# The four pieces of x issued on ACT's queue instead of SyncE's

## The chip, the cores and the metric

The kernel is one program on all eight NeuronCores of a Trainium2 chip, in one launch. Every core computes its own 64 of the 512 positions, from inputs that were laid out for it. The time is the device time of the slowest core, in microseconds. The kernel before took 526.56 us as the median of three runs (524.4, 526.56 and 543.54).

## The reference, cut to what matters

A trunk of two decoder layers over x (1 x 512 x 1024, float32):

```
h = x
layer 0: hn = rmsnorm(h) * gain; proj = hn @ ev_w_in      # q, k, v of 8 FoX and 8 stick-breaking heads, 8 gate columns
         h += concat(fox_attention, stick_breaking_attention) @ ev_w_out
layer 1: hn = rmsnorm(h) * gain; proj = hn @ od_w_in      # 16 query heads, 4 kv heads, rotary, window 128, sinks
         h += sliding_window_attention @ od_w_out
each layer: h += (silu(n @ w_gate) * (n @ w_up)) @ w_down,  n = rmsnorm(h)
            h += sigmoid(rmsnorm(h) @ ple_w_gate) * (p[i] @ ple_w_proj)
out = rmsnorm(h)
```

Only the start of layer 0 touches the change: the values of the first head group (256 columns) and the 8 forget gates, `hn @ w` for 264 columns, and the mean squares of x over its 1024 features. The norm's factor is put in afterwards, the gain is multiplied into x or into the weights.

## The kernel before, in words

**Tiling.** x comes transposed: 1024 features are 8 row blocks (`kt`) of 128 partitions, each 512 positions wide. `x_win` holds all 8 blocks; it is loaded in four pieces of two blocks, 512 KB each, every piece with its own semaphore `x_in[i]`. The weights come as a stream of 102 chunks of 256 columns. Chunk 0 is `w_first`, 264 columns wide (values of the first group and the gates), loaded in two halves of four row blocks, 528 KB each, with the semaphores `w0_in`. The chunks from 1 on are 1,024 KB each and go round a ring of slots: `load(n)` waits until the chunk that held the slot before has been used. Chunks 1 to 3 find their slots empty. Chunk 4 takes the place of `w_first` and waits for the first values.

**The queues.** All transfers are issued by SyncE, in the order of the code: the gains (28 KB), `w_first` half 0, x pieces 0 and 1, `w_first` half 1, x pieces 2 and 3, chunks 1 to 3, the masks and the small inputs, chunks 4 to 9, and so on. Nothing waits ahead of chunk 4, so up to there SyncE issues as fast as it can. ACT begins with a load of its function table (L695), then waits for the gains.

**The opening on each engine.** ACT goes through the 8 row blocks: it waits for the piece, rounds x times gain to `xw_hi` (L700) and squares x into `sq_win` (L701). Then it splits chunks 1 and 2 (`split_hi`, L669), and copies the values and gates out of PSUM as they become ready. DVE scales `w_first` half 0 by the gains (L1043), then for each piece writes the rest `xw_lo` (L1054) and adds up the squares (L1048); behind the first piece it scales half 1. It ends with the low part of chunk 1 (L994). TensorE runs `project_first_v` (L1508 to L1520): for each row block it waits for the scaled half and for the piece of x, and multiplies raw x with the scaled weights for the four groups of 128 positions, in float32 (L1516). Ahead of the last row block it takes the sums of squares (L1468), for which DVE's last addition has to be there. After it comes the k projection from chunk 1 (L1443 to L1445), from which on everything is ordered by TensorE, with short waits for the other engines. GpSimd builds constants, then takes the root factor of the mean squares (L541).

Of the kernel before, what the change touches and what calls it, by code (L numbers as in the profile page):

```python
# [69 lines left out]
def is_raw(n):  # L70

    return n >= N_K1 or n in (0, N_EMB[1])


def splits(n):

    return sum(not is_raw(k) for k in range(n + 1))
# [45 lines left out]
def raw_slot(n):  # L123
    return RAW_SLOT[n]


def raw_before(n):

    for k in range(n - 1, -1, -1):
        if raw_slot(k) == raw_slot(n):  # L130
            return k
    return None
# [7 lines left out]
def hybrid_trunk(nc, t):  # L140
# [3 lines left out]
    def at(name, shape, dt, kb):  # L144
        return nc.alloc_sbuf_tensor_at(name, shape, dt, offset=base + int(kb * KB))
# [52 lines left out]
    x_win = at("x_win", [P, KT, SEQ], F32, 141)  # L198
# [68 lines left out]
    with ExitStack() as ctx:  # L267
        def sem(name):
            return ctx.enter_context(nc.semaphore(name))
# [21 lines left out]
        x_in = [sem(f"x_in_{i}") for i in range(4)]  # L291
# [76 lines left out]
        def used(n):  # L368

            for g, n0 in enumerate(GROUP_CHUNK):  # L370
                if n == n0:
                    return v_ready, 4 * g + 4
                if n in (n0 + 1, n0 + 2):
                    return qk_ready, 4 * g + n - n0 + 2
            if n == N_K1:
                return k1_ready, 1
            if n == N_V1:
                return v1_ready, 2
            if n in N_EMB:
                return (e_ready[0], KT) if n == N_EMB[0] else (e_ready[1], 1)  # L380
            i = 0 if n < N_K1 else 1
            if i == 0 and N_DOWN[0] <= n < N_GATE[0] - 2:
                return down_used[0], n - N_DOWN[0] + 1
            if i == 1 and N_DOWN[1] <= n < N_GATE[1]:

                return down_used[1], n - N_DOWN[1] + (2 if n == N_GATE[1] - 1 else 1)
            if i == 1:
                starts = ((N_GATE[1], K_GATE), (N_FFN[1], K_FFN), (N_OUT[1], K_OUT), (N_Q1, 0))
                n0, k0 = next(s for s in starts if n >= s[0])
                return nat_ready, k0 + n - n0 + 1  # L390
            if n < N_FFN[0]:
                return delta_ready, DELTA[V_MIX[0]] + 2 * (n - N_OUT[0]) + 2
            if n < N_DOWN[0]:
                c, up = divmod(n - N_FFN[0], 2)
                return (u_ready if up else g_ready), c + 1
            if n < N_GATE[0]:
                return delta_ready, DELTA[V_FFN[0]] + KT
            return pg_ready, 2 * (n - N_GATE[0]) + 2
# [18 lines left out]
        def piece_bank(*piece):  # L417
            return PIECE_BANK[PIECES.index(piece)]
# [12 lines left out]
        @block.sync  # L431
        def _(sp):
            def load(n):
                before, slot = raw_before(n), raw_slot(n)
                if before is not None and is_raw(before):

                    sp.wait_ge(*used(before))
                elif before is not None:

                    sp.wait_ge(w_lo_done, splits(before))  # L440
                elif slot in WINDOW_SLOT:

                    sp.wait_ge(qk_ready, 16)
                    sp.wait_ge(v_ready, 16)
                    if slot == 10:
                        sp.wait_ge(pv_ready, PAIRS)
                elif slot in HID_SLOT:

                    sp.wait_ge(*{11: (down_used[0], 5), 12: (down_used[0], 8), 13: (delta_ready, 2 * KT)}[slot])
                elif slot in HOME_SLOT:  # L450

                    sp.wait_ge(*used(HOME_CHUNK[slot]))
                elif slot == SLOT_EMB:

                    sp.wait_ge(d_done[0], KT)
                    sp.wait_ge(pg_ready, KT)
                elif slot == SLOT_P:

                    sp.wait_ge(ssq_ready, 4)
                    sp.wait_ge(sum_done, 4 * KT)  # L460
                elif slot == SLOT_O:

                    sp.wait_ge(pv1_ready, NKV)
                elif n >= N_LATER:

                    sp.wait_ge(pv_ready, PAIRS)
                    sp.wait_ge(o_lo_done, PAIRS)
                sp.dma_start(w_raw[raw_slot(n)][:, :], t["w"][n - 1]).then_inc(slot_in[raw_slot(n)], 16)

            def load_x(i):  # L470
                sp.dma_start(x_win[:, 2 * i:2 * i + 2, :], t["x"][:, 2 * i:2 * i + 2, :]).then_inc(x_in[i], 16)

            def load_first(half):
                kts = slice(4 * half, 4 * half + 4)
                sp.dma_start(w_first[:, kts, :], t["w_first"][:, kts, :]).then_inc(w0_in[half], 16)

            sp.dma_start(gains[:, :], t["gains"]).then_inc(gains_in, 16)
            load_first(0)
            load_x(0)
            load_x(1)  # L480
            load_first(1)
            load_x(2)
            load_x(3)
            load(1)
            load(2)
            load(3)
            sp.dma_start(sb_mask_f[:, :, :], t["sb_mask"]).then_inc(mask_in[0], 16)
            sp.dma_start(fox_mask_f[:, :, :], t["fox_mask"]).then_inc(mask_in[1], 16)
            sp.dma_start(swa_mask_f[:, :], t["swa_mask"]).then_inc(mask_in[2], 16)
            sp.dma_start(pos_i[:, :], t["pos"]).then_inc(pos_in, 16)  # L490
            sp.dma_start(inv_freq, t["inv_freq"]).then_inc(freq_in, 16)
            sp.dma_start(gate_bias, t["bias"]).then_inc(bias_in, 16)
            sp.dma_start(valid[:, :], t["valid"]).then_inc(valid_in, 16)
            sp.dma_start(sinks, t["sinks"]).then_inc(sinks_in, 16)
            for i in L:
                sp.dma_start(ple_in[i][:, :, :], t[f"p{i}"]).then_inc(p_in[i], 16)
            for n in range(4, 10):
                load(n)

            sp.wait_ge(gate_step, 4)  # L500
            sp.dma_start(f_dram, gate_cum[:, :]).then_inc(f_out, 16)
            sp.wait_ge(f_out, 16)
            for f in range(NFOX):
                sp.dma_start(f_keys[:, f, :], f_dram[f:f + 1, :].broadcast_to([P, SEQ])).then_inc(f_in, 16)
            for n in range(10, N_ALL):
                load(n)
            for half in range(2):
                sp.wait_ge(res_done, half + 1)
                sp.dma_start(t["out"][:, 4 * half:4 * half + 4, :], result[:, 4 * half:4 * half + 4, :]).then_inc(out_sem, 16)
            sp.wait_ge(out_sem, 32)  # L510
# [148 lines left out]
        def _(act):  # L659
# [28 lines left out]
            def keep_v(g, b):  # L688
# [3 lines left out]
                    act.activation(gate_nat[:, b, :], ps[:, piece_bank("v", 0, b), CW:FCW], ACT.Copy, scale=r_col[:, b:b + 1])  # L692
                act.activation(v_nat[:, g % 2, b, :], ps[:, piece_bank("v", g, b), 0:CW], ACT.Copy, scale=r_col[:, b:b + 1]).then_inc(v_done, 1)

            act.preload_act_table_set("natural_log_exp_and_others")  # L695

            act.wait_ge(gains_in, 16)
# [1331 lines left out]
```

## Time and profile before

| | |
|---|---|
| median of 3 runs | 526.56 us |
| the profiled execution's own time | 524.33 us |
| its span on core 4, the slowest | 522.6 us |
| busy: TensorE, DVE, ACT, GpSimd | 95%, 54%, 50%, 19% |
| HBM read | 112.61 MB, 216 GB/s over the span |

The span runs from the first to the last instruction of a core, and the time of the execution is 1.7 us more than that of core 4. Times in the rows below are counted from the start of the span. In a chain of waits each row is work, or a wait for a transfer, that the end of the program hangs on. A busy share of TensorE counts each product from its first column to a modelled end, so neighbours overlap.

### The profile page before, as it was taken

How to read it: one execution, taken by the hardware profiler on the slowest of the kernel's cores; microseconds unless marked ns; L12 is line 12 of the kernel's file. 1: busy time of each engine (PE TensorE's matmuls, PEld its weight loads, DVE VectorE, ACT ScalarE, POOL GpSimd, SP SyncE). 2: the span in 40 equal slices, each digit the busy share in tenths (PEclk: the TensorE clock that was granted, in tenths of full speed). 3: DMA queues.
4: the chain of work that ended last, by engine and by line, in shares of the span. 5: the costliest groups of instructions: out<-in, count | busy, mean ns of one | idle time of the engine just before them, and what ended most of it. 6: DMA issues, size and time to landing. Idle time of an engine off the chain costs nothing.

```text
span 522.6 us, 8978 instructions; the slowest of 8 cores (518.1 to 522.6 us)
## 1 busy us (share of the span) xinstructions
PE 495.4 (95%) x3658; PEld 431.7 (83%) x3658; DVE 284.2 (54%) x461; ACT 259.3 (50%) x461; POOL 100.0 (19%) x120
## 2 busy tenths in 40 slices
PE   2989999999999988999999999999899989999995
PEld 2878898997897888899999999999797767777354
DVE  2856625447645748588878787556662351111013
ACT  3748718534434557666665555445462352222031
POOL 1030000000000118134354543002563000111000
PEclk9999999999999999799999999999799979999998
DMA  8982540600500459998686776889259999999970
GB/s 222 337 274 84 198 126 6 237 1 0 206 38 2 161 179 309 329 280 251 206 252 211 248 235 224 260 260 297 89 179 327 343 337 348 343 339 311 333 281 21
DMA packets 18232, 113.46 MB, mean 217 GB/s; under 512 B 2432, under 2 KB 3200, under 8 KB 5264
## 3 DMA queue, kind: packets, MB, share of 16 engines
q1 hardware_dynamic: 18192, 112.89, 66.0%
q8 instruction: 29, 0.48, 0.4%
q14 instruction: 11, 0.09, 0.1%
HBM read 112.61 MB, written 0.28 MB: 216 GB/s over the span
## 4 chain that ended last, share of the span: by engine, by line
PE 90%; DVE 5%; issue 2%; DMA 1%; ACT 1%; SPq 0%; POOLq 0%; POOL 0%; DVEq 0%; ACTq 0%
PE ps L1597 24%; PE ps L1608 15%; PE ps L1598 11%; PE ps L1563 3%; PE ps L1516 3%; PE ps L1443 3%; PE ps L1444 3%; PE ps L1445 3%; PE ps L1454 2%; PE ps L1499 2%; PE ps L1455 2%; PE ps L1456 2%; PE ps L1585 2%; DMA x_win<-in_x 1%; PE ps L1549 1%
## 5 line engine op out<-in xcount | busy, mean ns | idle before, releaser
L994 DVE TENSOR_TENSOR w_lo<-w_raw,w_hi 128x1024 fp32r<-128x1024 f32 x106 | 143.4, 1390 | 35.2 <-ACT w_hi L669 35.2
L669 ACT ACTIVATE w_hi<-w_raw 128x1024 fp32r<-128x1024 f32 x106 | 106.5, 1050 | 29.9 <-PE ps L1598 23.7
L1597 PE MATMUL ps<-x_two,w_hi 128*128 128x384 f32 x352 | 103.5, 367 | 1.7 <-issue 1.7
L1598 PE MATMUL ps<-x_two,w_lo 128*128 128x192 f32 x352 | 89.3, 254 | 0.0
L1597 PEld LDWEIGHTS ps<-x_two,w_hi 128*128 128x128 f32 x352 | 67.7, 192 | 2.7 <-issue 2.7
L1598 PEld LDWEIGHTS ps<-x_two,w_lo 128*128 128x128 f32 x352 | 68.8, 195 | 0.0
L1608 PE MATMUL ps<-w_raw,x 128*64 128x256 f32 x416 | 50.0, 381 | 0.2 <-DVE x L1368 0.2
L1597 PE MATMUL ps<-hid_two,w_hi 128*128 128x384 f32 x176 | 50.1, 359 | 0.0
L1598 PE MATMUL ps<-hid_two,w_lo 128*128 128x192 f32 x176 | 44.1, 250 | 0.0
L607 POOL TENSOR_TENSOR g_buf<-g_buf,r_tok 128x384 f32<-128x384 f32 (+1 forms) x22 | 25.6, 1164 | 75.4 <-ACT g_buf L854 38.3
L1608 PEld LDWEIGHTS ps<-w_raw,x 128*64 128x64 f32 x416 | 28.6, 137 | 11.5 <-DVE x L1368 0.6
L912 ACT ACTIVATE y_nat<-ps 128x256 f32<-128x256 f32 x34 | 13.1, 384 | 48.1 <-PE ps L1608 48.1
L1598 PEld LDWEIGHTS ps<-hid_two,w_lo 128*128 128x128 f32 x176 | 33.6, 191 | 0.0
L1597 PEld LDWEIGHTS ps<-hid_two,w_hi 128*128 128x128 f32 x176 | 33.1, 188 | 0.0
L838 ACT ACTIVATE low<-ps 128x384 f32<-128x384 f32 x22 | 10.8, 491 | 36.2 <-PE ps L1598 36.0
L597 POOL CAST p_two<-ple_in 128x384 fp32r<-128x384 f32 x1 | 0.5, 503 | 146.9 <-PE ps L1549 146.9
L747 ACT ACTIVATE weight_t<-ps 128x768 f32<-128x768 f32 x16 | 13.0, 810 | 31.4 <-PE ps L1563 20.4
L1454 PE MATMUL ps<-w_hi,xw 128*128 128x256 f32 x96 | 28.1, 293 | 0.0
L1455 PE MATMUL ps<-w_lo,xw 128*128 128x256 f32 x96 | 27.1, 283 | 0.0
L1456 PE MATMUL ps<-w_hi,xw 128*128 128x256 f32 x96 | 27.1, 283 | 0.0
L1516 PE MATMUL ps<-w_first,x_win 128*128 128x264 f32 x64 | 17.0, 430 | 9.5 <-DMA x_win<-in_x 9.5
L1443 PE MATMUL ps<-xw,w_hi 128*128 128x512 f32 x64 | 25.7, 402 | 0.0
(230 smaller groups left out, 1009.7 us busy)
## 6 DMA issues: line engine op xcount, KB each, us to landing
w_raw<-in_w SPq DMA_DIRECT2D x101, 1024.0 KB, 9.6
x_win<-in_x SPq DMA_DIRECT2D x4, 512.0 KB, 10.1
f_keys<-forget_cumsum SPq DMA_DIRECT2D x8, 256.0 KB, 5.3
w_first<-in_w_first SPq DMA_DIRECT2D x2, 528.0 KB, 7.1
fox_mask_f<-in_fox_mask SPq DMA_DIRECT2D x1, 512.0 KB, 19.3
sb_mask_f<-in_sb_mask SPq DMA_DIRECT2D x1, 384.0 KB, 18.7
out<-result SPq DMA_DIRECT2D x2, 128.0 KB, 1.8
ple_in<-in_p SPq DMA_DIRECT2D x1, 192.0 KB, 14.2
```

The source lines that it names most:

```text
L607: pool.tensor_tensor(g[:, c % 2, :, :], g[:, c % 2, :, :], r_two, ALU.mult).then_inc(gr_done[i], 1)
L669: act.activation(w_hi[split_slot(n)][:, HALF_CHUNK[e]], w_raw[raw_slot(n)][:, HALF_CHUNK[e]], ACT.Copy).then_inc(w_hi_done, 1)
L994: ins = dve.tensor_tensor(w_lo[split_slot(n)][:, cs], w_raw[raw_slot(n)][:, cs], w_hi[split_slot(n)][:, cs].bitcast(F32), ALU.subtract)
L1443: pe.matmul(outp, wh, hi(kt), start=first and a == 0, stop=False, skip_group_check=True)
L1444: pe.matmul(outp, wl, hi(kt), start=False, stop=False, skip_group_check=True)
L1454: pe.matmul(outp, hi[:, kt, t0:t0 + width], wh, start=kt == 0, stop=False)
L1455: pe.matmul(outp, hi[:, kt, t0:t0 + width], wl, start=False, stop=False)
L1456: ins = pe.matmul(outp, lo[:, kt, t0:t0 + width], wh, start=False, stop=kt == KT - 1)
L1516: ins = pe.matmul(ps[:, piece_bank("v", 0, b), 0:FCW], x_win[:, kt, b * P:(b + 1) * P], w_first[:, kt, :], start=kt == 0, stop=kt == KT - 1)
L1597: pe.matmul(outp, w_hi[split_slot(n)][:, c0:c0 + P], both.rearrange("q e n -> q (e n)"), start=first and a == 0, stop=False, skip_group_ch ...
L1598: ins = pe.matmul(outp[:, 0:KEPT], w_lo[split_slot(n)][:, c0:c0 + P], both[:, 0, :], start=False, stop=last and a == len(kts) - 1, skip_gr ...
L1608: ins = pe.matmul(ps[OWN * side:OWN * (side + 1), bank, 0:width], x(kt), w_raw[raw_slot(n)][:, c0:c0 + width], start=first and a < 2, stop ...
```

## The change

The four transfers of x are the same, with the same pieces, destinations and semaphores. They are issued by ACT now, in a row, ahead of its table load, and so on ACT's own queue. SyncE's list is what it was without them: gains, both halves of `w_first`, chunks 1 to 3, and what follows. No wait is added or removed on any engine.

```
--- before.py
+++ after.py
@@ -467,20 +467,13 @@
                     sp.wait_ge(o_lo_done, PAIRS)
                 sp.dma_start(w_raw[raw_slot(n)][:, :], t["w"][n - 1]).then_inc(slot_in[raw_slot(n)], 16)
 
-            def load_x(i):
-                sp.dma_start(x_win[:, 2 * i:2 * i + 2, :], t["x"][:, 2 * i:2 * i + 2, :]).then_inc(x_in[i], 16)
-
             def load_first(half):
                 kts = slice(4 * half, 4 * half + 4)
                 sp.dma_start(w_first[:, kts, :], t["w_first"][:, kts, :]).then_inc(w0_in[half], 16)
 
             sp.dma_start(gains[:, :], t["gains"]).then_inc(gains_in, 16)
             load_first(0)
-            load_x(0)
-            load_x(1)
             load_first(1)
-            load_x(2)
-            load_x(3)
             load(1)
             load(2)
             load(3)
@@ -692,6 +685,11 @@
                     act.activation(gate_nat[:, b, :], ps[:, piece_bank("v", 0, b), CW:FCW], ACT.Copy, scale=r_col[:, b:b + 1])
                 act.activation(v_nat[:, g % 2, b, :], ps[:, piece_bank("v", g, b), 0:CW], ACT.Copy, scale=r_col[:, b:b + 1]).then_inc(v_done, 1)
 
+            def load_x(i):
+                act.dma_start(x_win[:, 2 * i:2 * i + 2, :], t["x"][:, 2 * i:2 * i + 2, :]).then_inc(x_in[i], 16)
+
+            for i in range(4):
+                load_x(i)
             act.preload_act_table_set("natural_log_exp_and_others")
 
             act.wait_ge(gains_in, 16)
```

## Rows read from the trace of the kernel before

**Rows 1.** The page: the chain by engine; a group: busy us, mean ns | idle before.
```profile
PE 90%; DVE 5%; issue 2%; DMA 1%; ACT 1%; SPq 0%; POOLq 0%; POOL 0%; DVEq 0%; ACTq 0%
...
L994 DVE TENSOR_TENSOR w_lo<-w_raw,w_hi 128x1024 fp32r<-128x1024 f32 x106 | 143.4, 1390 | 35.2 <-ACT w_hi L669 35.2
```

**Rows 2.** Chain of waits, core 4, 0 to 60 us: start, duration, what.
```profile
1.70 7.68 DMA x_win<-in_x
...
9.51 14.93 PE ps L1516 x56
...
25.23 1.89 PE ps L1516 x8
```

**Rows 3.** Timeline, core 4, 0 to 40 us: start, duration, instruction, [idle before, releaser].
```profile
0.79 1.28 ACT L695 ACT_TABLE_LOAD   x1 [0.79 <-PEq L2024]
...
1.23 0.42 SPq L475 DMA_DIRECT2D w_first<-in_w_first  x1
...
1.70 0.90 SPq L471 DMA_DIRECT2D x_win<-in_x  x2
...
3.11 1.96 SPq L471 DMA_DIRECT2D x_win<-in_x  x2
...
5.64 1.26 DVE L1043 TENSOR_TENSOR w_first<-w_first,gains 128x1056 f32<-128x1056 f32 x1 [5.64 <-DMA w_first<-in_w_first]
...
9.46 0.72 ACT L700 ACTIVATE xw<-x_win,gains 128x512 fp32r<-128x512 f32 x1 [7.39 <-DMA x_win<-in_x]
...
17.05 0.71 ACT L700 ACTIVATE xw<-x_win,gains 128x512 fp32r<-128x512 f32 x1
...
20.42 1.41 DVE L1048 TENSOR_TENSOR sq_win<-sq_win 128x512 f32<-128x512 f32 x2
```

**Rows 4.** Timelines of other cores: cores 3, 5 (DVE), then 3, 6, 5 (TensorE).
```profile
8.08 1.26 DVE L1043 TENSOR_TENSOR w_first<-w_first,gains 128x1056 f32<-128x1056 f32 x1 [8.08 <-DMA w_first<-in_w_first]
7.88 1.26 DVE L1043 TENSOR_TENSOR w_first<-w_first,gains 128x1056 f32<-128x1056 f32 x1 [7.88 <-DMA w_first<-in_w_first]
9.40 15.41 PE L1516 MATMUL ps<-w_first,x_win 128*128 128x264 f32 x56 [9.40 <-DVE w_first L1043]
9.30 14.29 PE L1516 MATMUL ps<-w_first,x_win 128*128 128x264 f32 x56 [9.30 <-DVE w_first L1043]
9.72 15.57 PE L1516 MATMUL ps<-w_first,x_win 128*128 128x264 f32 x56 [9.72 <-DMA x_win<-in_x]
```

**Rows 5.** Stretches: width, busy us (instructions) by engine, granted clock, DMA share, GB/s.
```profile
3.00:9.50 6.50, 0.00 (x0) 0.02 (x1) 1.26 (x1) 0.04 (x1) 0.74 (x3) 1.00 1.00 260
9.50:11.60 2.10, 2.09 (x5) 1.69 (x6) 1.00 (x2) 2.10 (x4) 0.00 (x0) 1.00 1.02 339
...
14.76:19.30 4.54, 4.54 (x22) 3.89 (x21) 4.47 (x8) 4.54 (x8) 0.00 (x0) 1.00 1.02 383
```

**Rows 6.** Issues of `w_first`, x and chunks 1 to 3, core 4: issue to landing.
```profile
L475 SPq DMA_DIRECT2D w_first<-in_w_first x2: 421/426/432, 1.2 to 2.6; - x2
...
DMA to landing us min/median/max: 4.3/7.1/9.8
...
L471 SPq DMA_DIRECT2D x_win<-in_x x4: 424/542/1259, 1.7 to 4.4; - x4
...
DMA to landing us min/median/max: 7.7/10.1/11.6
...
L468 SPq DMA_DIRECT2D w_raw<-in_w x3: 696/710/814, 5.1 to 6.6; - x3
...
DMA to landing us min/median/max: 13.4/15.5/18.6
```

**Rows 7.** Spans and mean granted TensorE clock of cores.
```profile
core 4: 522.6 us, clock 0.977
core 5: 521.2 us, clock 0.980
core 6: 518.1 us, clock 0.983
```

More of the change, by code:

```diff
@@ L468, in load @@
                 sp.dma_start(w_raw[raw_slot(n)][:, :], t["w"][n - 1]).then_inc(slot_in[raw_slot(n)], 16)
-            def load_x(i):
-                sp.dma_start(x_win[:, 2 * i:2 * i + 2, :], t["x"][:, 2 * i:2 * i + 2, :]).then_inc(x_in[i], 16)
             def load_first(half):
@@ L478, in _ @@
             load_first(0)
-            load_x(0)
-            load_x(1)
             load_first(1)
-            load_x(2)
-            load_x(3)
             load(1)
@@ L693, in keep_v, with load_x @@
                 act.activation(v_nat[:, g % 2, b, :], ps[:, piece_bank("v", g, b), 0:CW], ACT.Copy, scale=r_col[:, b:b + 1]).then_inc(v_done, 1)
+            def load_x(i):
+                act.dma_start(x_win[:, 2 * i:2 * i + 2, :], t["x"][:, 2 * i:2 * i + 2, :]).then_inc(x_in[i], 16)
+            for i in range(4):
+                load_x(i)
             act.preload_act_table_set("natural_log_exp_and_others")
```

## Prediction

> **What bounds the kernel now.** I began with the page of the profile: by the table above TensorE is busy 95% of the span, and the chain that ended last lies on it for 90%, so a change that leaves its work alone can gain only where TensorE waits [rows 1]. The change touches only the opening, so the next view was the chain of waits in order of time over the first 60 us [rows 2]. It opens with 7.68 us in which everything waits for the first piece of x; from 9.51 us on, TensorE works through 56 records of the first value projection (a float32 product appears as two records, so eight belong to each of the eight row blocks `kt`), the sums of squares, and the last eight records. The timeline of SyncE and of DVE and ACT beside it [rows 3] shows the order of the issues and that nothing in that stretch makes TensorE wait again: x pieces 1 to 3 and the second half of the first chunk are there before their row blocks come up. So one moment sets the opening: the later of "x piece 0 has landed" and "the first half of `w_first` has landed and DVE has scaled it".
>
> On the slowest core the halves of that pair stand far apart: the weights landed by 5.64 us and were scaled at 6.90 us, x came at 9.38. That isn't so everywhere. On cores 3 and 6 TensorE's release is put down to DVE's scaling, which on core 3 could not begin before 8.08 us; on core 5 it began at 7.88 us [rows 4]. There the weights have little or no room to come later.
>
> **The change, part by part.** (1) ACT gets four issues ahead of its table load. SyncE took 0.90 us for two of them and 1.96 us for the other two [rows 3], together 2.86 us; from 0.79 us that brings ACT to 3.65, and the table load of 1.28 us to 4.93. ACT now sits idle 7.39 us until x lands, so 4.5 us of cover are left over: cost nothing. Were each as slow as the slowest of SyncE's four (1.26 us, [rows 6]), ACT would be ready at 7.1 us, still ahead of x; only issues of over 1.9 us each would show.
>
> (2) SyncE loses those 2.86 us of issuing. `w_first` half 0 stays its second issue, at 1.23 us; half 1 moves from 2.64 to about 1.7, chunk 1 from 5.11 to about 2.3, and chunks 2 and 3, the masks and small inputs follow. Chunk 4 waits for the value projection, whose records end at 27.1 us (25.23 + 1.89, [rows 2]), and is not moved by this. Issuing earlier gives nothing by itself: the 16 DMA engines are at a share of 1.00 from 3 to 9.5 us and of 1.02 in two later stretches [rows 5].
>
> (3) x piece 0 is issued at 0.80 instead of 1.70 us, but beside the weights and no longer behind them. Together they are 1,040 KB and ended at 9.38 us when they went one after the other. If the engines share their time between the queues, the pair still ends near 9.4 us less the 0.4 us by which the first large transfer now starts sooner (0.80 against 1.23), and both members end near the end of the pair. For x piece 0 that is 9.0 us, a little earlier. For the weights it is the other way: bounds are 5.5 us (x takes nothing from them) and 9.4 us (they end where the pair ends now). I take 8.9, near the upper end, since two transfers of nearly equal size that share one resource end together.
>
> (4) After the weights DVE needs its gap of 0.11 us (landing at 5.53 = 1.23 + 4.3, start at 5.64) and 1.26 us for the scaling [rows 3, 6], and TensorE then starts within 0.06 us as on core 3. That is 8.9 + 0.11 + 1.26 + 0.06 = 10.3 us instead of 9.51: **0.8 us later**. With the bounds of (3) TensorE starts between 9.0 (x piece 0 decides, -0.5) and 10.8 us (+1.3).
>
> The Trainium skill ("DMA: Bandwidth & Descriptors", section "Issuing engines are not separate DMA queues") says that transfers issued by different engines run on the same 16 DMA engines and interleave, so issuing on two saves only the sequencer's time. By that rule the gain is bounded by the 0.9 us of earlier issue and sharing is what costs; a forecast that ignored it would let both land alone.
>
> (5) x pieces 1 to 3 now compete with `w_first` half 1 and chunks 1 to 3. Piece 3, the last, landed by 16.0 us (4.4 + 11.6) [rows 6]. By equal bytes it ends when 2,048 KB of x and as much on SyncE's queue have gone: both halves and chunk 1, which is what had gone when chunk 1 landed, 5.11 + 13.4 = 18.5 us. Who needs it? ACT starts `kt` 6 at 17.05 us and DVE ends the last sum of squares at 21.83: 4.8 us. TensorE asks for that sum at 24.4 (9.51 + 14.93), or 25.2 when it starts 0.8 us late. So piece 3 may land as late as 20.4 us; at 18.5 it costs nothing. TensorE itself asks for pieces 1, 2 and 3 with 40, 24 and 8 of the 56 records to go; at 0.236 us a record (1.89 us for the last eight) that is 15.0, 18.8 and 22.6 us, later than each could land by that account. `w_first` half 1, needed at 18.8 us, lands near its present 12.4. Chunk 1's split follows the sums on DVE, from 21.8 us on; its first half, 1.39 us [rows 1], is wanted at 27.1, so a shift of 1.5 us (18.5 for 17.05) is covered.
>
> (6) Behind TensorE's start its order is fixed, so its delay is passed on one to one, at most. What can take part of it back is the pace. The first records came slowly, 5 in a stretch of 2.10 us, against 22 in 4.54 us later, at a granted clock of 1.00 in both [rows 5]; how long that lasts differs by core: 56 records took 14.29 us on core 6 and 15.57 on core 5 [rows 4]. I cost this at nothing and put 0.7 us either way in the range.
>
> **Sum.** 0 + 0 + 0.8 + 0 = +0.8 us on the profiled execution's 524.33 us (span 522.6): 525.1. The runs shown are 524.4, 526.56 and 543.54, with 526.56 their median; the profiled one is at their low end. Around the middle of the two close ones, 525.5, I predict **526.3 us**.
>
> **Rivals.** *A, piece 3 comes too late (slower).* The packets of a chunk are twice those of x (8 KB per partition against 4). If the engines take turns by packet, x's 512 packets go beside 512 of SyncE: half 0, half 1, chunks 1 and 2. Then piece 3 lands with chunk 2, near 5.9 + 15.5 = 21.4 us, and pieces 0 and 1 hardly differ from (3). The sums of squares end at 26.2 instead of 21.8, 1.0 us after TensorE asks; with (4) that is +1.8 us, 527.3. It decides from 20.4 us on; each microsecond past it costs one, and being slower by over 2% would need a landing at 30. For it: pieces so unequal on full engines; against: one queue alone can't show how two share. The same page of the Trainium skill, "Queues, rings and completion order", states turns between queues by whole packets, which speaks for this case.
>
> *B, the two queues overlap (faster).* From 3 to 9.5 us the DMA engines moved 260 GB/s, against 383 later. If a second queue fills those gaps, x piece 0 lands with the weights at 5.5 and TensorE starts at 6.9 us, -2.6 on core 4. But cores 3 and 5 got their weights near 8 us and can't start before 9.4 and 9.2. Core 5 started at 9.72 [rows 4] and has a span of 521.2 [rows 7]; at best it comes to 520.7, 1.9 us under core 4's present 522.6, so the slowest core gains no more: 523.6. For it: the low rate; against: the engines' share of 1.00 in that very stretch.
>
> *C, no difference.* x piece 0 goes first and the weights lose only room they have (up to 8.0 us on core 4): TensorE starts within 0.3 us of now, 525.5. Also here if turns between queues are rare.
>
> **Chances.** Forecast 0.4, A 0.2, B 0.22, C 0.18. The terms give 523.6 to 527.3; the pace and the runs' own spread (1.1 each side of their middle) widen it to 522.5 to 530. About 2% is what a measurement of this kernel can tell from no change: faster by over 2% would take 10 us where the whole opening wait is 9.5, so 0.02; slower 0.03; within 0.95. The spans of the cores differ by 4.5 us at clocks of 0.977 to 0.983 [rows 7], more than any case here is worth.
>
> **What would show it.** In the changed profile: DVE's first scaling starts near 8.9 us instead of 5.64 (at 5.6 with TensorE near 7: B); TensorE's first record near 10.3 with DVE named as its releaser, not the x transfer; ACT's `kt` 6 delayed behind a wait for x; between TensorE's records 56 and 57 no wait for `sq_win` (a wait of 1 us or more: A). The forecast is wrong if TensorE starts before 9.2 us, or if ACT's issues run past 8 us.

## The result, and the profile after

The changed kernel took 528.52 us in the median of six runs (527.84 to 529.1), the kernel before 526.58 in six of its own. The ratio is 1.0053, with a 95% interval of 1.0037 to 1.0069: by it the change is 2.8 us slower (1.9 to 3.6), where +0.8 was forecast. Here and below a ratio leaves out runs in which the cores of a die ran at a lower clock, which happened to every kernel; where I name single times of a kernel, such runs are left out too. The profiled execution took 527.84 us.

The spans and granted clocks of three cores; core 7 is now the slowest (answers to [rows 7]):

```profile
core 4: 522.2 us, clock 0.983
...
core 6: 521.1 us, clock 0.983
core 7: 526.1 us, clock 0.977
```

The chain of waits of core 7 in order of time, 0 to 60 us (start, duration, what; answers to [rows 2]):

```profile
1.23 10.29 DMA w_first<-in_w_first
11.63 1.27 DVE w_first L1041
12.94 15.05 PE ps L1514 x56
...
28.78 1.89 PE ps L1514 x8
```

The 7.68 us wait for x has given way to one of 10.29 us for the first half of `w_first`, with DVE's scaling behind it. TensorE starts at 12.94 us, 3.4 later than core 4 did before and 3.8 later than core 7 itself, which had started at 9.15. The 56 records behind it take 15.05 us, within the spread of before (14.29 to 15.73). Behind its first record of the k projection (30.31 us) core 7 needs 495.8 us to its end, as core 4 did before behind its own at 26.76: the whole difference between the two slowest cores arises in the opening.

The timeline of the same core (start, duration, instruction, [idle before, releaser]; answers to [rows 3]):

```profile
0.80 2.74 ACTq L689 DMA_DIRECT2D x_win<-in_x  x4
...
1.23 0.89 SPq L472 DMA_DIRECT2D w_first<-in_w_first  x2
...
3.57 1.28 ACT L693 ACT_TABLE_LOAD   x1 [3.57 <-issue]
...
7.21 0.72 ACT L698 ACTIVATE xw<-x_win,gains 128x512 fp32r<-128x512 f32 x1 [2.36 <-DMA x_win<-in_x]
...
12.12 0.72 ACT L698 ACTIVATE xw<-x_win,gains 128x512 fp32r<-128x512 f32 x1 [2.54 <-DMA x_win<-in_x]
...
21.18 0.72 ACT L698 ACTIVATE xw<-x_win,gains 128x512 fp32r<-128x512 f32 x1 [4.03 <-DMA x_win<-in_x]
...
23.73 1.41 DVE L1046 TENSOR_TENSOR sq_win<-sq_win 128x512 f32<-128x512 f32 x2
...
27.83 0.95 PE L1466 MATMUL ps<-ones,sq_win 128*128 128x1 f32 x8
```

ACT's four issues and its table load end at 4.85 us, as forecast. x piece 0 is there at 7.2 us, 2 us sooner than before. Piece 1 is usable only at 12.1 us, half a microsecond behind the weights, and piece 3 at 21.2, after a wait of 4 us. DVE ends the sums of squares at 25.1 us; TensorE comes for them at 27.8 and doesn't wait.

What became of the weights is told by the packets that each queue moved. The transfers of core 7, cut to 3 to 5, 5 to 7, 7 to 9 and 9 to 11.5 us (q10 is ACT's queue, q1 SyncE's; packets, MB, share of the 16 engines):

```profile
q10 hardware_dynamic: 77, 0.30, 82.7%
q1 hardware_dynamic: 40, 0.02, 5.4%
...
q10 hardware_dynamic: 76, 0.26, 50.7%
q1 hardware_dynamic: 58, 0.24, 48.9%
...
q1 hardware_dynamic: 70, 0.27, 56.7%
q10 hardware_dynamic: 70, 0.27, 52.6%
...
q1 hardware_dynamic: 80, 0.29, 46.9%
q10 hardware_dynamic: 86, 0.31, 40.3%
```

From 5 us on the two queues move packets in similar numbers. Before that SyncE's queue is busy with something tiny: 40 packets, 0.02 MB, beside 77 packets and 0.30 MB of x. Those are mostly the gains, 28 KB in 128 packets of 224 bytes, of which many had gone earlier: from 2 to 3 us SyncE's queue moved 105 packets and ACT's 27. So the turns aren't strictly one for one while the packets are tiny; counted from the start the queues stand at 148 and 104 packets by 5 us, 206 and 180 by 7, 276 and 250 by 9. The landings of the gains, `w_first` and x on this core (answers of the kind of [rows 6]; first the gains before, then all three after):

```profile
L477 SPq DMA_DIRECT2D gains<-in_gains x1: 372/372/372, 0.8 to 0.8; - x1
...
DMA to landing us min/median/max: 2.0/2.0/2.0
...
L474 SPq DMA_DIRECT2D gains<-in_gains x1: 377/377/377, 0.8 to 0.8; - x1
...
DMA to landing us min/median/max: 4.4/4.4/4.4
...
L472 SPq DMA_DIRECT2D w_first<-in_w_first x2: 419/420/422, 1.2 to 1.7; - x2
...
DMA to landing us min/median/max: 10.3/11.5/12.6
...
L689 ACTq DMA_DIRECT2D x_win<-in_x x4: 413/450/1339, 0.8 to 2.2; - x4
...
DMA to landing us min/median/max: 6.3/11.9/19.0
```

My theory 1 came from these rows: the two queues get turns packet by packet, about one for one, whatever a packet's size. Every transfer here is 128 rows of one packet each, 8 for each of 16 engines on average. So transfers pair off by their place in the queues: gains with x piece 0, half 0 with piece 1, half 1 with piece 2, chunk 1 with piece 3. Half 0 has lost not one piece's worth of time but two. The landings bear this out on every core: half 0 lands 0.2 to 0.7 us ahead of piece 1, half 1 0.3 to 1.6 us ahead of piece 2, chunk 1 0.5 to 1.7 us ahead of piece 3 (only the gains, at 0.6 to 3.1 us ahead of piece 0, lie looser), while in the kernel before piece 1 landed 1.3 to 2.9 us behind piece 0. Turns by whole transfers would have kept such a distance between half 0 and piece 1. The rivals left: sharing by bytes; a second queue that is slow in itself (core 7 moved 225 GB/s from 3 to 9.5 us, core 4 before 260, core 7 before 245); and the late piece 3 as the real cost.

### The profile page after: what moved, and what is told of

Read it like the earlier page. It is cut to its first block, busy times and chain, and to the rows that moved or that the text cites. A ratio compares the mean times of both kernels' runs of the same rounds, so it can differ in the third digit from the quotient of the medians.

```text
span 526.1 us, 8978 instructions; the slowest of 8 cores (521.1 to 526.1 us)
## 1 busy us (share of the span) xinstructions
PE 495.4 (94%) x3658; PEld 431.7 (82%) x3658; DVE 284.2 (54%) x461; ACT 259.4 (49%) x461; POOL 100.2 (19%) x120
## 4 chain that ended last, share of the span: by engine, by line
PE 89%; DVE 5%; issue 2%; DMA 2%; ACT 1%; POOLq 0%; POOL 0%; DVEq 0%; SPq 0%; ACTq 0%
PE ps L1595 24%; PE ps L1606 15%; PE ps L1596 11%; PE ps L1561 3%; PE ps L1514 3%; PE ps L1441 3%; PE ps L1442 3%; PE ps L1443 3%; PE ps L1452 2%; PE ps L1497 2%; PE ps L1453 2%; PE ps L1454 2%; PE ps L1583 2%; DMA w_first<-in_w_first 2%; PE ps L1547 1%
## 5 line engine op out<-in xcount | busy, mean ns | idle before, releaser
L662 ACT ACTIVATE w_hi<-w_raw 128x1024 fp32r<-128x1024 f32 x106 | 106.4, 1050 | 29.8 <-PE ps L1596 23.5
L600 POOL TENSOR_TENSOR g_buf<-g_buf,r_tok 128x384 f32<-128x384 f32 (+1 forms) x22 | 25.6, 1164 | 75.4 <-ACT g_buf L852 38.3
L1606 PEld LDWEIGHTS ps<-w_raw,x 128*64 128x64 f32 x416 | 28.6, 137 | 11.5 <-DVE x L1366 0.6
L1514 PE MATMUL ps<-w_first,x_win 128*128 128x264 f32 x64 | 17.1, 432 | 12.9 <-DVE w_first L1041 12.9
L836 ACT ACTIVATE low<-ps 128x384 f32<-128x384 f32 x22 | 10.8, 491 | 36.3 <-PE ps L1596 36.2
L745 ACT ACTIVATE weight_t<-ps 128x768 f32<-128x768 f32 x16 | 12.9, 809 | 31.1 <-PE ps L1561 20.4
L1514 PEld LDWEIGHTS ps<-w_first,x_win 128*128 128x128 f32 x64 | 13.6, 216 | 15.6 <-DVE w_first L1041 12.9
## 6 DMA issues: line engine op xcount, KB each, us to landing
w_first<-in_w_first SPq DMA_DIRECT2D x2, 528.0 KB, 11.5
```

What stands on the lines that cost most here:

```text
L600: pool.tensor_tensor(g[:, c % 2, :, :], g[:, c % 2, :, :], r_two, ALU.mult).then_inc(gr_done[i], 1)
L662: act.activation(w_hi[split_slot(n)][:, HALF_CHUNK[e]], w_raw[raw_slot(n)][:, HALF_CHUNK[e]], ACT.Copy).then_inc(w_hi_done, 1)
L1514: ins = pe.matmul(ps[:, piece_bank("v", 0, b), 0:FCW], x_win[:, kt, b * P:(b + 1) * P], w_first[:, kt, :], start=kt == 0, stop=kt == KT - 1)
L1606: ins = pe.matmul(ps[OWN * side:OWN * (side + 1), bank, 0:width], x(kt), w_raw[raw_slot(n)][:, c0:c0 + width], start=first and a < 2, stop ...
```

## The experiments

Means over the eight cores of the profiled execution, in us from the start of each span. "x 0" is ACT's first use of x, "half 0" the start of DVE's first scaling, "block 6" ACT's start on row block 6, "first k" TensorE's first record of the k projection.

| kernel | x 0 | half 0 | TensorE starts | block 6 | first k | ratio to before (95%) |
|---|---|---|---|---|---|---|
| before | 9.24 | 6.91 | 9.30 | 17.5 | 26.8 | |
| changed | 6.30 | 11.30 | 12.61 | 20.8 | 29.8 | 1.0053 (1.0037 to 1.0069) |
| gains on ACT | 11.49 | 6.20 | 11.53 | 25.6 | 32.9 | 1.016 (1.0099 to 1.022) |
| gains on ACT, chunks wait | 10.82 | 6.41 | 10.87 | 17.8 | 28.2 | |
| gains twice | 6.16 | 12.68 | 13.99 | 17.4 | 31.4 | 1.0078 (1.0052 to 1.0105) |
| chunks wait | 6.37 | 10.91 | 12.22 | 16.4 | 29.8 | 1.0048 (1.0028 to 1.0068) |
| chunks wait, half packets | 9.20 | 8.89 | 10.20 | 17.8 | 27.8 | |
| x 0 alone on ACT, second time | 6.21 | 8.40 | 9.71 | 16.7 | 26.7 | 1.0013 (0.9997 to 1.0028) |
| one queue, landing order | 6.56 | 11.31 | 12.62 | 19.7 | 29.9 | |
| the same, second time | 6.86 | 11.56 | 12.87 | 19.7 | 29.9 | 1.0076 (1.0059 to 1.0093) |
| quarters, second time | 7.93 | 5.50 | 7.98 | 17.7 | 25.6 | 0.997 (0.9958 to 0.9982) |

**The gains on ACT's queue.**

```
-            sp.dma_start(gains[:, :], t["gains"]).then_inc(gains_in, 16)
...
+            act.dma_start(gains[:, :], t["gains"]).then_inc(gains_in, 16)
             for i in range(4):
                 load_x(i)
```

> The gains are issued by ACT ahead of the four x pieces, so SyncE's queue begins with w_first half 0; everything else as in the changed kernel. Theory 1 (the engines take turns between the two queues packet by packet, whatever a packet's size, so the 128 small packets of the gains, 28 KB, hold up SyncE's queue for as long as a whole 512 KB piece of x): half 0 now takes turns with the gains and lands by 5 to 7 us instead of 10.5 to 12.4; x piece 0 takes turns with half 1 and lands between 9 and 11.5 us; TensorE starts at 9.2 to 11.6 us, released by x, against 11.8 to 13.7 in the changed kernel; ratio to the kernel before 1.000 to 1.004. Theory 2 (shares by bytes, the whole delay comes from x and the weights being served together): moving 28 KB changes nothing, half 0 lands near 11.5, TensorE starts near 12.9 us, ratio 1.005.

The order of the steps came as theory 1 has it, with TensorE's start at 9.6 to 12.9 us partly later than forecast; the sum did not. Core 5 of this kernel, its slowest (timeline):

```profile
6.82 1.26 DVE L1041 TENSOR_TENSOR w_first<-w_first,gains 128x1056 f32<-128x1056 f32 x1 [6.82 <-DMA gains<-in_gains]
...
11.25 12.81 PE L1514 MATMUL ps<-w_first,x_win 128*128 128x264 f32 x48 [11.25 <-DMA x_win<-in_x]
...
26.50 0.72 ACT L698 ACTIVATE xw<-x_win,gains 128x512 fp32r<-128x512 f32 x1 [3.98 <-DMA x_win<-in_x]
...
26.61 2.02 PE L1514 MATMUL ps<-w_first,x_win 128*128 128x264 f32 x8 [2.55 <-DMA x_win<-in_x]
30.61 1.02 PE L1466 MATMUL ps<-ones,sq_win 128*128 128x1 f32 x8 [1.98 <-DVE sq_win L1046]
31.50 3.36 PE L1514 MATMUL ps<-w_first,x_win 128*128 128x264 f32 x8
```

28 KB moved from one queue to the other turned the pairs round: half 0 is early (on this core the gains land after it) and x piece 0 late, with TensorE waiting for x again. Sharing by bytes can't do that. What I had left out is that the later x pieces are moved back too: ACT's list has become one transfer longer and SyncE's one shorter. Piece 3 now pairs with chunk 3, two chunks later than in the changed kernel (on core 0 they land at 26.6 and 26.3 us, on core 5 at 26.5 and 25.3), and TensorE waits 2.55 us for it and 1.98 for the sums. Then the last eight records take 3.36 us in this row. The stretches of the same core (width, busy us of TensorE, weight loads, DVE, ACT and GpSimd, granted clock, DMA share, GB/s):

```profile
28.00:30.00 2.00, 0.63 (x3) 0.19 (x1) 1.58 (x4) 2.00 (x4) 0.00 (x0) 1.00 0.24 76
30.00:32.00 2.00, 1.39 (x10) 1.38 (x11) 2.00 (x3) 2.00 (x3) 0.00 (x0) 1.00 0.00 0
32.00:34.00 2.00, 2.00 (x6) 1.56 (x5) 0.81 (x2) 1.06 (x3) 1.02 (x1) 0.51 0.04 8
```

TensorE was busy 0.63 and 1.39 us of two stretches of 2 us, and in the next its granted clock was 0.51, the lower of its two levels. So the k projection begins on this core, the slowest, at 34.3 us, against 26.8 on the slowest core of before (core 4): 7.5 of the 7.6 us between their spans of 530.2 and 522.6. They are made up of 1.7 us of later start, the two waits and 1.3 us of the lower clock (3.36 against the 2.03 that these records take on other cores). The late squares are the mechanism of my rival A, but the time, 531.88 to 534.08 us, lies far beyond its 527.3, since piece 3 landed at 24.7 to 26.6 us and not at 21.4.

**The same, with the chunks held back until x has landed.**

```
             load_first(1)
+            sp.wait_ge(x_in[3], 16)
             load(1)
```

> The kernel with the gains issued by ACT ahead of x, in which SyncE also holds chunk 1 and all behind it back until x piece 3 has landed. The run with the gains on ACT alone was slower than forecast (1.016); there x piece 3 landed at 24.7 to 26.6 us and TensorE waited at row block 6 and again for the sums of squares, about 2 us each. Theory 1 (these waits come from the chunks that take turns with x, one more than in the changed kernel): x piece 3 lands by 17 us, both waits are gone, TensorE starts where it did (9.6 to 12.9 us, released by x) and the ratio falls to 1.001 to 1.005. Rival (something else of issuing the gains on ACT costs the rest): the ratio stays at 1.010 or more.

Block 6 starts at 17.8 instead of 25.6 us, both waits of TensorE are gone on all eight cores, and three runs took 526.83, 527.54 and 528.38 us instead of 531.88 to 534.08. No comparable run of the kernel before stands beside them, so there is no ratio; the middle one is 0.2 to 0.7% above its 524.0 to 526.7 elsewhere. The waits came from the chunks beside x (two more than in the changed kernel, not one as I had written). Beyond TensorE's start at 10.87 us these runs show no cost of the gains on ACT.

**The gains loaded twice.**

```
             sp.dma_start(gains[:, :], t["gains"]).then_inc(gains_in, 16)
+            sp.dma_start(gains_copy[:, :], t["gains"]).then_inc(copy_in, 16)
             load_first(0)
```

> The changed kernel with the gains loaded a second time, into an unused 28 KB, between the first load and w_first half 0 on SyncE's queue. Theory 1 (turns by packet): 8 more small packets for each engine let x piece 1 pass as well, so half 0 lands with x piece 2, at 13.5 to 15.5 us instead of 10.5 to 12.4, and TensorE starts 2.5 to 3.5 us later than in the changed kernel (15 to 16.5 us); ratio to the kernel before 1.009 to 1.013. Theory 2 (shares by bytes): 28 KB more at over 200 GB/s are 0.1 us, and one issue 0.4 us; ratio 1.005 to 1.006.

Another 28 KB on SyncE's queue put the weights back by 1.4 us in the mean, where bytes allow 0.1 and the issue 0.4. Core 5 (timeline):

```profile
12.49 1.26 DVE L1045 TENSOR_TENSOR w_first<-w_first,gains 128x1056 f32<-128x1056 f32 x1 [12.49 <-DMA w_first<-in_w_first]
...
13.80 15.31 PE L1518 MATMUL ps<-w_first,x_win 128*128 128x264 f32 x56 [13.80 <-DVE w_first L1045]
```

On this core half 0 landed just ahead of x piece 2, for which ACT waited until 12.72 us: the pairing is theory 1's. The size isn't. I had expected 2.5 to 3.5 us and took the landing of piece 2 from the changed kernel, where two large pairs stand ahead of its end. Here one of the two is the tiny copy with piece 1, and beside it piece 1 landed at 7.6 to 9.2 us, against 10.6 to 12.6 beside half 0. The ratio of 1.0078 lies below my 1.009, with an interval that reaches it.

**The chunks held back, in the changed kernel.**

> The changed kernel, but SyncE waits until x piece 3 has landed before it issues chunk 1 and all that follows, so x pieces 2 and 3 have no chunk beside them. Theory 1: the cost lies in half 0 alone, which is ahead of the chunks; it lands at 10.5 to 12.4 us as in the changed kernel, x piece 3 lands near 16 instead of 18 to 21 us, TensorE starts as late as in the changed kernel and the ratio stays 1.003 to 1.007. Rival (the late x piece 3 and ACT's wait of 4 us for it carry the cost): the ratio falls to 1.000 to 1.002.

Block 6 starts 4.4 us earlier (16.4 for 20.8) and the ratio stays: 1.0048 against 1.0053. The late piece 3 costs the changed kernel nothing that can be measured here. TensorE's start moves by 0.4 us only, and the k projection begins at the same 29.8.

**Half the packet size.** The same kernel, and x issued by row blocks (the waits on `x_in` ask for 32 instead of 16):

```
             def load_x(i):
-                act.dma_start(x_win[:, 2 * i:2 * i + 2, :], t["x"][:, 2 * i:2 * i + 2, :]).then_inc(x_in[i], 16)
+                for kt in (2 * i, 2 * i + 1):
+                    act.dma_start(x_win[:, kt:kt + 1, :], t["x"][:, kt:kt + 1, :]).then_inc(x_in[i], 16)
```

> Like the run in which SyncE holds chunk 1 back until x has landed, but each x piece is issued as two transfers of one row block each, with 2 KB for a partition instead of 4, so the same bytes of x come in twice as many packets. Theory 1 (turns by packet): half 0 of w_first has now only one row block ahead of it and one beside it, 512 KB of x instead of 1,024, and lands together with x piece 0 at 8.5 to 9.8 us instead of 9.7 to 12.2; x piece 0 lands later than before (8.5 to 9.8 instead of 5.4 to 7.2); TensorE starts at 10 to 11.2 us; ratio 1.001 to 1.003. Theory 2 (turns by bytes or by transfer, whatever the packets): half 0 lands as in the other run, mean start of TensorE 12.2 us, ratio 1.004 to 1.006.

Transfers of core 0, from 5 to 7 us (queue: packets, MB, share):

```profile
q1 hardware_dynamic: 85, 0.35, 64.0%
q10 hardware_dynamic: 83, 0.16, 33.6%
```

Packets are still equal in number, and the bytes now stand 2 to 1 for the weights. Half 0 is ready at 8.9 instead of 10.9 us and x piece 0 at 9.2 instead of 6.4: they land together, on each core within 0.2 to 0.8 us, which is what my prediction had assumed for the changed kernel. Sharing by bytes would have left half 0 where it was. Turns by whole transfers would have moved it too; against them speak the landings in the changed kernel. TensorE starts at 10.20 us, and my forecast for that case was 10.3. Two runs took 525.01 and 526.98 us.

**Piece 0 alone on ACT.**

```
-            for i in range(4):
-                load_x(i)
+            load_x(0)
```

Pieces 1 to 3 go back to their places on SyncE's queue.

> Only x piece 0 is issued by ACT; pieces 1 to 3 stay on SyncE's queue where they were in the kernel before. Theory 1: x piece 0 takes turns with the gains and lands at 4 to 7 us; half 0 of w_first then has the engines to itself and lands at 8 to 9.4 us, when the two together had landed before; TensorE starts at 9.4 to 10.8 us, released by DVE's scaling; ratio to the kernel before 1.000 to 1.003. Theory 2 (by bytes): x piece 0 and half 0 both land near 9 us, same ratio, but x piece 0 is not early. Theory 3 (a second queue in itself slows the transfers, 225 GB/s against 260 from 3 to 9.5 us): half 0 still lands beyond 10 us, ratio 1.004 or more.

> Only x piece 0 on ACT again, for a ratio. In its first run TensorE's mean start was 10.05 us, 0.74 later than in the kernel before, released by DVE's scaling: ratio 1.000 to 1.003.

In the second run x piece 0 was used from 6.2 us on average, half 0 was scaled from 8.4 instead of 6.9, and TensorE started at 9.71 (8.4 to 10.8); the ratio is 1.0013, with an interval that holds 1. The first run gave 524.71 and 524.93 us. An ACT queue of one piece, beside the gains, takes one transfer's time from the weights, and they have about that much to give. Most of the changed kernel's loss comes from pieces 1 to 3.

**No second queue, but the order in which the changed kernel's transfers landed.**

```
             sp.dma_start(gains[:, :], t["gains"]).then_inc(gains_in, 16)
-            load_first(0)
             load_x(0)
             load_x(1)
-            load_first(1)
+            load_first(0)
             load_x(2)
-            load_x(3)
+            load_first(1)
             load(1)
+            load_x(3)
```

> No second queue at all: SyncE issues everything, in the order in which the changed kernel's transfers landed (gains, x pieces 0 and 1, w_first half 0, x piece 2, half 1, chunk 1, x piece 3, chunks 2 and 3). Theory 1 (the two queues take turns by packet, which does no more than put half 0 of w_first behind x pieces 0 and 1; the second queue has no cost or gain of its own): half 0 lands at 10.5 to 12.4 us, TensorE starts at 11.8 to 13.7 us released by DVE's scaling, ratio to the kernel before 1.003 to 1.007, as in the changed kernel. Rival (the second queue in itself makes transfers slower, 225 GB/s against 260 from 3 to 9.5 us): half 0 lands a microsecond or more earlier than in the changed kernel, near 10, ratio 1.001 to 1.003.

> The one queue in the landing order of the changed kernel again, for a ratio. In its first run TensorE's mean start was 12.62 us, against 12.61 in the changed kernel, so theory 1 (order alone, no cost of a second queue) says a ratio of 1.004 to 1.007; the rival says 1.003 or less.

TensorE's mean start is 12.62 and 12.87 us, against 12.61 in the changed kernel, and core 7 of the first run reads like core 7 above (timeline):

```profile
11.68 1.26 DVE L1043 TENSOR_TENSOR w_first<-w_first,gains 128x1056 f32<-128x1056 f32 x1 [11.68 <-DMA w_first<-in_w_first]
...
12.99 14.98 PE L1516 MATMUL ps<-w_first,x_win 128*128 128x264 f32 x56 [12.99 <-DVE w_first L1043]
```

This one queue moved 211 GB/s from 3 to 9.5 us on that core. Over all eight cores the mean is 247 GB/s before, 239 in the changed kernel and 239 here, so the lower rate of the changed kernel isn't the second queue's either. The ratio of 1.0076 is a little above what I had expected, and its interval overlaps that of the changed kernel; the first run gave 527.71 and 527.88 us. As far as these runs can tell them apart, the change is a reordering of transfers and nothing else.

**Quarters, on one queue.** If the order is all that counts, what comes first should be no larger than TensorE's first two row blocks need. `w_first` is loaded and scaled in quarters, with four semaphores, and DVE scales quarter i + 1 behind x piece i:

```
             load_first(0)
             load_x(0)
+            load_first(1)
             load_x(1)
-            load_first(1)
+            load_first(2)
+            load_first(3)
             load_x(2)
             load_x(3)
```

> An attempt at a faster kernel, on the one queue of the kernel before: w_first is loaded and scaled in four quarters of two row blocks, in the order gains, quarter 0, x piece 0, quarter 1, x piece 1, quarters 2 and 3, x pieces 2 and 3. TensorE needs 804 KB instead of 1,068 KB for its first row block, so x piece 0 should land 264 KB earlier: at 260 GB/s 1.0 us, near 8.3 us, and quarter 0 with its half as long scaling well before. TensorE starts at 8.0 to 8.7 us, ratio 0.997 to 0.999, if the pace behind the start stays the same; if the later row blocks then wait for x or for DVE, no gain.

> The quarters of w_first again, for a ratio: the first time the kernel before had no close run beside it. There TensorE started at 6.9 to 9.0 us (mean 7.96, against 9.31 in the kernel before) and waited 0.35 to 0.89 us for the sums of squares on four cores. So 1.35 us earlier, less up to 0.9 where the sums are late: ratio 0.997 to 0.999.

Core 4 of the second run (timeline):

```profile
7.12 14.88 PE L1518 MATMUL ps<-w_first,x_win 128*128 128x264 f32 x56 [7.12 <-DMA x_win<-in_x]
...
22.89 1.02 PE L1470 MATMUL ps<-ones,sq_win 128*128 128x1 f32 x8 [0.89 <-DVE sq_win L1050]
```

TensorE starts at 7.98 us on average, 1.3 earlier than before, and the ratio is 0.997 (0.9958 to 0.9982): 1.6 us faster than the kernel before, and faster than the changed one. The first run gave 7.96 us, and times of 523.53 and 523.79. On this core 0.89 us of the gain went back into a wait for the sums of squares, which is the next limit.

## Why the prediction was wrong

**What held.** The opening is set by the later of "x piece 0" and "half 0, scaled"; the change turned the order of the two; TensorE's releaser became DVE; the delay was passed on nearly one to one (start +3.3 us, first k +3.0, time +2.8). ACT's issues and table load were covered: 4.85 us on core 7 for the forecast 4.93. Rivals B and C are out: TensorE starts 3.3 us later, not near 7 us and not within 0.3 of before.

**The step that failed is (3), the landing of half 0.** I took 8.9 us and gave 9.4 as its upper bound; it was scaled from 11.3 us on average (10.5 to 12.4). The bound rested on a pair, x piece 0 with half 0, that doesn't exist. I had counted the gains as 28 KB, nothing beside 1,040, and they are 128 packets, as many as a piece of x has. Beside them piece 0 went through almost alone, and the partner of half 0 was piece 1. Where the packets of x were halved, half 0 and piece 0 did land together, and the 10.2 us at which TensorE then started is my 10.3: the arithmetic behind the wrong pair was sound. With the right pair the earlier rows would have served: gains, pieces 0 and 1 and half 0 are 1,580 KB, which is what stood ahead of the end of x piece 1 in the kernel before. There that piece landed at 10.3 to 12.0 us, here half 0 at 10.4 to 12.3.

**Step (5) had the wrong bound, at no cost.** By equal bytes I had piece 3 at 18.5 us. On core 7 it came at 21.2 (19.1 to 22.0 over the cores), close to rival A's 21.4, in part by luck: A had paired it with chunk 2 and left out the gains, and it landed with chunk 1. The price of A didn't follow, since TensorE was 3.3 us late itself: the sums were ready at 25.1 and wanted at 27.8. Holding the chunks back removed the lateness and left the ratio as it was. A's price was paid in the kernel with the gains on ACT, where piece 3 came 5 us later still.

I had worked turns by packet out in A, with a chance of 0.2, and there only for pieces 2 and 3; "pieces 0 and 1 hardly differ" was its mistake and step (3)'s at once. The Trainium skill ("DMA: Bandwidth & Descriptors", section "Queues, rings and completion order") has each engine go round its queues and switch at packet boundaries. This trace agrees, with 76 to 58, 70 to 70 and 86 to 80 packets of ACT's and SyncE's queue in three stretches and 83 to 85 where ACT's were halved. By the same sentence a packet is typically 9 to 17 descriptors (single moves), and the engine drains it whole before it switches. Here the measurement decides: an engine's share of a transfer is about 8 rows, and if it were drained whole, half 0 and piece 1 would land a transfer apart, where they landed within 0.7 us. The turns were about row for row, for rows of 224 and of 4,096 bytes, except in the first microsecond with its 105 to 27 packets. Whether they are taken in the engines or where the packets are made, no run here shows.

The range of 522.5 to 530 holds 528.52, and within 2% held; the size was three and a half times the forecast, and the interval (1.9 to 3.6 us) leaves the forecast out.

## What to carry to other kernels

Two queues added no bandwidth here, where the engines were full (239 GB/s against 247); they reordered, by packets. So before moving transfers to a second queue, write both queues down transfer by transfer, count packets instead of bytes (the 28 KB over 128 partitions counted about as much as 512 KB), and pair them off: what lands with what is then known, and the operand that everything waits for must be in the first pairs. Where only the order counts, one queue in the order of need, with the first pieces cut to what the first work needs, did better (0.997).

## What I had not expected of the hardware

A transfer of 28 KB on one queue let 512 KB of the other pass: its own landing went from 2.0 to 4.4 us on core 7, and taken off that queue it moved the next transfer's use by 5.1 us (half 0 at 6.20 for 11.30). And waits of 2.55 and 1.98 us in the opening, with work between them, were followed by a granted clock of 0.51 (near 1.2 GHz) on core 5 of the kernel with the gains on ACT: eight records in 3.36 us. Cores 2, 3 and 7 took 3.68, 3.46 and 3.24 us for them. Core 0 took 3.55 us for the eight records before, behind its first wait of 1.93 us and at a granted clock of 0.50, and 2.03 for the last eight, as cores 1, 4 and 6 did. What decides between the cores I haven't tested.
